# A two-part encoder kernel: where the second part takes its w_in, w_up and w_down from

**Trace summary.** The page is one execution under the profiler, slowest core; times in us unless marked ns, Lnnn a source line. Parts: engine busy times, 40 slices in busy tenths (PEclk is TensorE's granted clock), DMA queues, the critical chain, the costliest instruction groups (busy, mean ns, idle before and its releaser), DMA issues.

```text
span 1914.7 us, 37799 instructions; the slowest of 8 cores (1889.8 to 1914.7 us)
## 1 busy us (share of the span) xinstructions
PE 1629.5 (85%) x11452; PEld 1053.2 (55%) x11452; DVE 1179.3 (62%) x2548; ACT 976.9 (51%) x2058; POOL 645.6 (34%) x678
## 2 busy tenths in 40 slices
PE   3439988868689999999975898877868999999997
PEld 1115554424467777777742454543436777777775
DVE  0025876735467777777743578774547777777774
ACT  0026777645444454554524578765645455544452
POOL 3253210324343333333335321022535333333333
PEclk9759999869799999999986899995989999999999
DMA  9982332599991011011174223349999101101011
GB/s 133 164 203 74 103 98 91 143 202 259 189 154 46 23 45 45 23 45 39 35 160 142 73 91 120 97 108 216 239 228 166 46 23 46 42 27 45 31 38 45
DMA packets 100189, 196.16 MB, mean 102 GB/s; under 512 B 8838, under 2 KB 54022, under 8 KB 99736
## 3 DMA queue, kind: packets, MB, share of 16 engines
q0 software_dynamic: 64672, 60.04, 23.0%
q1 hardware_dynamic: 35320, 133.71, 21.1%
HBM read 220.18 MB, written 33.57 MB: 133 GB/s over the span
## 4 chain that ended last, share of the span: by engine, by line
PE 59%; DMA 14%; DVE 9%; issue 8%; ACT 6%; POOL 2%; SPq 1%; another core or an unknown queue 1%; DVEq 0%; ACTq 0%; POOLq 0%
PE ps L899 27%; PE ps L915 14%; DMA x<-s_arena 6%; PE ps L689 5%; PE ps L673 4%; DMA s_arena<-w_down 3%; DMA s_arena<-w_ada 2%; DVE s_arena L1341 2%; PE ps L760 2%; ACT s_arena L985 2%; DVE s_arena L1321 2%; PE ps L744 1%; DMA s_arena<-xs 1%; DVE ps L1208 1%; PE ps L632 1%
## 5 line engine op out<-in xcount | busy, mean ns | idle before, releaser
L899 PE MATMUL ps<-s_arena 128*128 128x258 bf16 x5632 | 681.2, 274 | 10.4 <-SPq L617 8.7
L899 PEld LDWEIGHTS ps<-s_arena 128*128 128x128 bf16 x5632 | 548.8, 98 | 158.6 <-issue 16.6
L1441 POOL TENSOR_TENSOR s_arena<-s_arena 128x256 bf16<-128x256 f32 x352 | 257.0, 730 | 604.3 <-ACT s_arena L1101 568.9
L1321 DVE SCALAR_TENSOR_TENSOR s_arena<-ps,s_convw,s_arena 128x256 f32<-128x256 f32 x704 | 337.2, 479 | 194.2 <-ACT s_arena L1089 191.4
L1089 ACT ACTIVATE s_arena<-ps,s_convb,s_convw 128x256 f32<-128x256 f32 x352 | 199.5, 567 | 476.4 <-PE ps L899 475.9
L915 PE MATMUL ps<-s_arena 128*128 128x512 bf16 x1408 | 367.6, 382 | 23.3 <-DMA s_arena<-w_down 10.0
L1324 DVE SCALAR_TENSOR_TENSOR s_arena<-ps,s_convw,s_arena 128x256 f32<-128x256 f32 x704 | 340.5, 484 | 75.6 <-DVE s_arena L1321 2.8
L915 PEld LDWEIGHTS ps<-s_arena 128*128 128x128 bf16 x1408 | 134.2, 98 | 139.6 <-issue 50.7
L1093 ACT ACTIVATE s_arena<-ps,s_convb,s_convw 128x256 f32<-128x256 f32 x352 | 196.9, 559 | 4.6 <-POOL s_arena L1441 4.4
L1376 POOL TENSOR_SCALAR s_arena<-s_arena,s_stat 128x1024 bf16<-128x1024 f32 x37 | 105.1, 2842 | 212.7 <-ACT s_stat L950 212.7
L985 ACT ACTIVATE s_arena<-ps 128x360 bf16<-128x360 f32 (+3 forms) x256 | 132.5, 528 | 83.6 <-DVE ps L1208 42.5
(11 more groups left out here) (91 smaller groups left out, 1593.6 us busy)
## 6 DMA issues: line engine op xcount, KB each, us to landing
s_arena<-rpbT SPq DMA_DIRECT2D x64, 640.0 KB, 4.5
s_arena<-w_up POOLq DMA_DIRECT2D x44, 512.0 KB, 63.3
s_arena<-xs SPq DMA_DIRECT2D x37, 512.0 KB, 4.8
s_arena<-xp SPq DMA_DIRECT2D x32, 512.0 KB, 8.7
x<-s_arena SPq DMA_DIRECT2D x32, 512.0 KB, 10.2
s_arena<-x SPq DMA_DIRECT2D x32, 512.0 KB, 3.3
s_arena<-w_ada POOLq DMA_DIRECT2D x48, 256.0 KB, 11.4
s_arena<-w_down POOLq DMA_DIRECT2D x44, 256.0 KB, 23.9
```

The lines of the kernel that those rows point to most:

```text
L899: ins = pe.matmul(bank(2 * st_ + which)[:, 0:258], lhsT=wup2[j // 2][:, kc, which * 256 + j % 2 * 128: which * 256 + j % 2 * 128 + 128], r ...
L1321: dve.scalar_tensor_tensor(out=buf, in0=bank(2 * st_ + w)[:, 0:256], scalar=cw[:, ch, 0:1], in1=buf, op0=ALU.mult, op1=ALU.add).then_inc(d ...
L1441: pool.tensor_tensor(out=G[:, k % GSLOTS, :], in0=cv[st_], in1=sg[st_], op=ALU.mult).then_inc(g_G, 1)
```

**Timings so far.**

- time, median of 3 runs (lowest to highest): 1926.83 us (1915.82 to 2104.47)
- profiled execution: time; span of its slowest core: 1916.0 us; 1914.7 us
- spans of the 8 cores: 1889.8 to 1914.7 us
- busy: TensorE, VectorE, ScalarE, GpSimd: 85%, 62%, 51%, 34%
- HBM read, written (this core): 220.18 MB, 33.57 MB

**Computes.**

```python
def encoder_layer(x, c, ...):
    mod = silu(c) @ w_ada + b_ada                  # shifts, scales, gates
    h = rmsnorm(x) * (1 + sc1) + sh1
    q, k, v, u = split(h @ w_in)                   # w_in 1024 x 2048
    a = neighborhood_attention(q, k, v, rpb)
    p = multiscale_pool(u, w_pool, pool_scale)
    x = x + g1 * (concat(a, p) @ w_out)
    h = rmsnorm(x) * (1 + sc2) + sh2
    gate, val = split(dwconv3(h @ w_up))           # w_up 1024 x 5632
    return x + g2 * ((silu(gate) * val) @ w_down)  # w_down 2816 x 1024

y_prompt = encoder_layer(x_prompt, c_prompt, ...)  # 8 sequences of 2048
y_sample = encoder_layer(x_sample, c_sample, ...)  # 2 sequences of 8192, the same weights
```

**Patch.** In part 0 SP writes the bf16 weights, as they lie on chip, to DRAM scratch: w_in as one store once it has landed, and w_up and w_down as 11 stores each at the start of the feed-forward, each behind the load of its block. In part 1 SP loads w_in, w_up and w_down from the scratch through the hardware queue, and GpSimd issues no loads of these. GpSimd's first w_up load of part 0 also waits for the store of w_in, and SP's loads of part 1's w_in wait for all stores.

```diff
+
+    winc_d = nc.dram_tensor("winc", [128, 8, 2048], BF16, kind="Internal").ap()
+    wupc_d = nc.dram_tensor("wupc", [11, 128, 8, 512], BF16, kind="Internal").ap()
+    wdnc_d = nc.dram_tensor("wdnc", [11, 128, 2048], BF16, kind="Internal").ap()
...
+        l_winc = sem("l_winc")
+        l_wupc = [sem("l_wupc%d" % m) for m in range(11)]
+        l_wdnc = [sem("l_wdnc%d" % m) for m in range(11)]
+        st_win = sem("st_win")
+        st_wup = sem("st_wup")
+        st_wdn = sem("st_wdn")
...
-                pe.wait_ge(l_win, 128 * (part + 1))
+                if part == 0:
+                    pe.wait_ge(l_win, 128)
+                else:
+                    pe.wait_ge(l_winc, 128)
...
-                            pe.wait_ge(l_wup[j // 2], 32 * (part + 1))
+                            if part == 0:
+                                pe.wait_ge(l_wup[j // 2], 32)
+                            else:
+                                pe.wait_ge(l_wupc[j // 2], 16)
...
-                                pe.wait_ge(l_wdn[j], 16 * (part + 1))
+                                if part == 0:
+                                    pe.wait_ge(l_wdn[j], 16)
+                                else:
+                                    pe.wait_ge(l_wdnc[j // 2], 16)
...
@@ -1403,17 +1422,21 @@
                     pool.dma_start(out=wout[:, kc, :], in_=wout_v[:, kc, :]).then_inc(l_wout, 16)
                 pool.wait_ge(p_qk, q0 + len(QK[part]))
                 pool.wait_ge(p_uv, u0 + len(UV[part]))
-                for m in range(4):
-                    load_up(m)
+                if part == 0:
+                    pool.wait_ge(st_win, 16)
+                    for m in range(4):
+                        load_up(m)
                 pool.wait_ge(p_ss, q0 + len(QK[part]))
                 pool.wait_ge(p_wp, m0 + 20)
-                for m in range(4, 7):
-                    load_up(m)
+                if part == 0:
+                    for m in range(4, 7):
+                        load_up(m)
                 pool.wait_ge(stage, 4 * (2 + 3 * part))
 
                 o0 = before(NS, part)
-                for m in range(7, 9):
-                    load_up(m)
+                if part == 0:
+                    for m in range(7, 9):
+                        load_up(m)
                 for n in range(NS[part]):
                     M = 128 if out_order(part)[n] < 16 else 2
                     pool.wait_ge(d_otmp, o0 + n + 1)
@@ -1428,9 +1451,6 @@
                 f0 = FUNITS * part
                 e0 = 32 * part
                 for k in range(FUNITS + DN_LAG):
-                    if part == 0 and k == FUNITS - 12:
-                        pool.wait_ge(p_up, f0 + FUNITS - NJ + 8)
-                        load_win()
                     if k < FUNITS:
                         st_ = k % 3
                         pool.wait_ge(a_silu, f0 + k + 1)
@@ -1440,9 +1460,9 @@
                             pool.wait_ge(p_dnq, FUNITS * part + NJ * (fr // NJ) + 11 + (fr % NJ) // 2 + 1)
                         pool.tensor_tensor(out=G[:, k % GSLOTS, :], in0=cv[st_], in1=sg[st_],
                                            op=ALU.mult).then_inc(g_G, 1)
-                    if k < 2:
+                    if part == 0 and k < 2:
                         load_up(9 + k)
-                    elif k < 13:
+                    elif part == 0 and k < 13:
                         load_down(2 * k - 4)
                         load_down(2 * k - 3)
                     if down_step(k) is not None and down_step(k)[2] == 10:
@@ -1483,6 +1503,10 @@
                 order = out_order(part)
                 s0 = NUNIT * part
                 sp.dma_start(out=mpool, in_=mpool_d[part]).then_inc(l_mpool, 16)
+
+                def load_up(m):
+                    sp.dma_start(out=wup2[m], in_=wupc_d[m]).then_inc(l_wupc[m], 16)
+
                 pre, slots, base = INSLOTS[part]
 
                 def load_tab(bh):
@@ -1492,6 +1516,9 @@
 
                 for bh in range(3):
                     load_tab(bh)
+                if part == 0:
+                    sp.wait_ge(l_win, 128)
+                    sp.dma_start(out=winc_d, in_=win).then_inc(st_win, 16)
                 for t in pre[:-3]:
                     sp.wait_ge(g_xn, n0 + t + 1)
                     load_xt(part, t + 3)
@@ -1520,14 +1547,24 @@
 
                 sp.wait_ge(p_qk, len(QK[0]) * part + len(QK[part]))
                 sp.wait_ge(p_uv, len(UV[0]) * part + len(UV[part]))
+                if part == 0:
+                    sp.wait_ge(st_win, 16)
                 sp.wait_ge(d_qk, len(QK[0]) * part + len(QK[part]))
                 sp.wait_ge(p_pool, 20 * part + 20)
                 sp.dma_start(out=g1row, in_=gate_d[0][b:b + 1, :].partition_broadcast(128)).then_inc(l_g1, 16)
                 for n in range(3):
                     load_x(n)
+                if part == 1:
+                    sp.wait_ge(p_ss, len(QK[0]) + len(QK[1]))
+                    sp.wait_ge(p_wp, 40)
+                    for m in range(7):
+                        load_up(m)
                 stage_barrier(sp, 2 + 3 * part)
                 for n in range(3, 5):
                     load_x(n)
+                if part == 1:
+                    for m in range(7, 9):
+                        load_up(m)
                 sp.dma_start(out=g2row, in_=gate_d[1][b:b + 1, :].partition_broadcast(128)).then_inc(l_g2, 16)
                 for n in range(NS[part]):
                     if order[n] < 16:
@@ -1544,9 +1581,28 @@
                 stage_barrier(sp, 3 + 3 * part)
 
                 e0 = 32 * part
+                if part == 1:
+                    for m in range(9, 11):
+                        load_up(m)
+                    for m in range(11):
+                        sp.dma_start(out=abf(97 + 4 * m, [2048]), in_=wdnc_d[m]).then_inc(l_wdnc[m], 16)
                 for ev in range(2):
                     sp.dma_start(out=x1r[ev], in_=x1_d[part][ev * 128:(ev + 1) * 128, :]).then_inc(l_x1r[ev], 16)
+                if part == 0:
+                    for m in range(11):
+                        sp.wait_ge(l_wup[m], 32)
+                        sp.dma_start(out=wupc_d[m], in_=wup2[m]).then_inc(st_wup, 16)
+                    for m in range(11):
+                        sp.wait_ge(l_wdn[2 * m], 16)
+                        sp.wait_ge(l_wdn[2 * m + 1], 16)
+                        sp.dma_start(out=wdnc_d[m], in_=abf(97 + 4 * m, [2048])).then_inc(st_wdn, 16)
                 for ev in range(16):
+                    if ev == 13 and part == 0:
+                        sp.wait_ge(st_wup, 16 * 11)
+                        sp.wait_ge(st_wdn, 16 * 11)
+                        sp.wait_ge(p_up, FUNITS - NJ + 8)
+                        for kc in range(8):
+                            sp.dma_start(out=win[:, kc, :], in_=winc_d[:, kc, :]).then_inc(l_winc, 16)
                     if ev == 15 and part == 0:
                         sp.wait_ge(p_up, FUNITS - NJ + 14)
                         for t in range(3):
```

**After the run.** Run time went up by 2.3%.

The kernel went from 1921.88 to 1961.9 us (medians): the ratio is 1.0229, with a 95% interval of 1.0193 to 1.0265. So it is slower, by about 2.3%, and the interval begins just under 2%; the forecast was 1936 us, and 1961.9 lies near the upper end of its range of 1903 to 1966. (Some executions of every kernel here run with one die slower, 2104.47 us among those of before, 2025.8 us of the kernel with the w_up stores last; the medians count them, the ratios and the times of single executions leave them out.)

A forecast was written before the change was run, and what follows sets the result against it. It took TensorE, nearly full, to bound the feed-forwards, and DMA engines saturated by casting weight loads part 1's output projection. Terms 10 + 20 - 15 - 5 = +10 us took 1926.8 to about 1936 us, within 1903 to 1966.

The forecast's parts named there:

- What part 1 would gain: Part 1: about 15 us of 25 idle in the output projection, and 5 of 6 at the start of the feed-forward.
- most of that time had lain under TensorE's work: Part 1's weight loads fall from about 158 us of engine time to 65, mostly hidden under TensorE work.
- The w_in store ahead of an x tile: Part 0's projection: the 4.2 MB store leaves SP at 133 us, ahead of x tile 3's load, about +10 us.
- the term of the sum for the stores of w_up and w_down: Part 0's feed-forward: first nine w_up stores, 9.4 MB or 29 us, share saturated engines while w_down lands, about +20 us.
- TensorE gives nothing back later: Part 0's feed-forward: TensorE later recovers none of the about 20 us lost to the w_up stores.
- The forecast of no change: Whole kernel: about 1936 us from 1926.8, no change by 2%; chance 0.75 for within 2%.
- the four terms: Whole kernel: +10 w_in store, +20 w_up stores, -15 part 1's output projection, -5 its feed-forward start; sum +10 us.
- the strongest way to slower: w_down 30 us late, tile 3 20 us late, part 1's projection gains nothing: about 1975 us; slower by over 2%: 0.16.

**Why the prediction was wrong.**

The main cause of the slowdown: the stores of w_up and w_down were issued while w_up and w_down were still landing in part 0, and took DMA engine time (hardware-queue work, mostly these stores, was 49.5% of it from 500 to 650 us on the slowest core) from loads that TensorE waited for. Part 0's feed-forward grew from 487.0 to 534.7 us, and TensorE's wait for w_down in it from 4.9 to 45.9 us. With these stores held until w_down had landed, and nothing else altered, the feed-forward took 486.9 us and the kernel 1914.4 us.

- What part 1 would gain was right. The forecast took 15 us for its output projection, where casting weight loads had crowded the x1 stores, and 5 us for the start of its feed-forward; measured were 12.6 and 6.4 us. The hardware queue took 127 us more of engine time for the stores and the loads together, the software queue about 160 less, and as forecast most of that time had lain under TensorE's work.
- The w_in store ahead of an x tile was right in mechanism and a little small: forecast 10 us, measured 13.7. SP held back the x loads until w_in had landed (131.7 us in place of 112.6 on the slowest core), and the first of them, behind the store, is then in the chain for 16.9 us. With the store moved behind all but the last of these loads, and the stores of w_up and w_down late as well, the stage was back at 275.3 us, and the kernel at 1901.6. The Trainium skill, "DMA: Bandwidth & Descriptors", section "Queues, rings and completion order", has each engine take the descriptors of one queue in ring order; the load that came behind 4.2 MB of its own queue agrees, with 16.9 us where x loads without w_in or a store ahead of them needed 3.3 and 4.1.
- The step that failed is the term of the sum for the stores of w_up and w_down: "the first nine, 9.4 MB or 29 us, share the saturated engines: about +20 us". It measured 47.7 us, and two things were wrong in it. First, it counted only the w_up stores whose blocks had already landed. Each later block frees its own store the moment it lands, so the last two w_up stores and nearly all w_down stores also stood ahead of the last w_down load: 17.3 MB, or 54 us at 322 GB/s, in place of 9.4. With the w_down stores held back the cost was 36.0 us, with the w_up stores put last it was 13.4. Second, 29 us were cut to 20 with no row for the cut. In a stretch where the engines are full and TensorE waits for the loads, a store costs nearly its whole engine time: at 322 GB/s the 11.5 MB of w_up are 35.8 us and came to 36.0, at most 5.2 MB of w_down are 16 us and came to 13.4, and all 17.3 MB are 54 us and came to 47.7 (49 at the 354 GB/s that the stores reached alone). The lower granted clock after the stall is in these 47.7 us, with at least 4.5 us on the slowest core.
- "TensorE gives nothing back later" held: from about 640 us on the feed-forward ran at its old pace, 1.77 us for 16 products, and the delay stayed to the end.
- The forecast of no change came in the main from that one term. With what was measured in place of the four terms the sum is 13.7 + 47.7 - 12.6 - 6.4 = 42 us; the medians differ by 40, and the two traced executions by 48, of which 5.6 lie in stages that had no term. The outcome that the prediction described as the strongest way to slower (the long stores take half the engines or more, w_down and the tile come late) is what happened, but with part 1's gain kept.
- Not foreseen and not explained: 3.8 us more in part 0's output projection. Every run with the change, in whatever form, shows 98 to 100 us there against 96.1 in the one profile of before, whose cores spread from 87 to 102; whether the change causes it is open.

**What to carry to other kernels.**

Background stores are free only where no load that an engine waits for stands in the DMA queues beside them; in a stretch with full DMA engines their bytes are paid nearly in full (36.0 us for 11.5 MB here), and a store that is released by a load's landing lines up with the loads that follow it. Count all traffic that can start before the last needed load, not only what is ready at the start. Here the same stores, those of w_up and w_down 60 us later and that of w_in behind the x loads, turned 2.3% of loss into 1% of gain.

**What the runs showed of the hardware.**

In the kernel before, casting loads through the software queue moved 136 GB of bf16 per second of engine time (60.04 MB in 440 us), plain transfers through the hardware queue 331 (133.71 MB in 404 us). So storing and loading the weights once more took less engine time (127 us) than casting them once more (about 160 us).

Two queues with work outstanding did not get equal shares of the engines. From 545 to 570 us of the changed kernel, on its slowest core, the packets of the stores took 73.7% and those of the casting loads 44.3% (they overlap), though by number the software queue had 3.4 times as many (2325 and 690).
